# Decay rows spread by TensorE instead of through HBM, and each recurrence's last chunk closed ahead of the next projection

### What does this kernel compute?

```python
def _gated_delta_rule(q, k, v, beta, g):
    q = _l2norm(q) * (dk ** -0.5)
    k = _l2norm(k)
    qc, kc, vc = _to_chunks(q), _to_chunks(k), _to_chunks(v)
    bc = _to_chunks_s(beta)
    G = jnp.cumsum(_to_chunks_s(g), axis=-1)
    ...
    decay = jnp.where(causal, jnp.exp(jnp.where(causal, diff, 0.0)), 0.0)    # diff[i, j] = G[i] - G[j]
    kb = kc * bc[..., None]
    a_kk = jnp.einsum('nbhid,nbhjd->nbhij', kb, kc) * decay
    lhs = jnp.eye(CHUNK, dtype=jnp.float32) + jnp.tril(a_kk, -1)
    rhs = jnp.concatenate([vc * bc[..., None], kb * jnp.exp(G)[..., None]], axis=-1)
    sol = lax.linalg.triangular_solve(lhs, rhs, left_side=True, lower=True, unit_diagonal=True)
    u, w = sol[..., :dv], sol[..., dv:]
    a_qk = jnp.einsum('nbhid,nbhjd->nbhij', qc, kc) * decay
    ...
    def step(S, inp):
        u_n, w_n, aqk_n, qd_n, kd_n, gl_n = inp
        v_new = u_n - jnp.einsum('bhcd,bhde->bhce', w_n, S)
        o = jnp.einsum('bhcd,bhde->bhce', qd_n, S) + jnp.einsum('bhij,bhje->bhie', aqk_n, v_new)
        S = S * gl_n[..., None, None] + jnp.einsum('bhcd,bhce->bhde', kd_n, v_new)
        return S, o
    ...

def second_block(x, ...):
        h = _rmsnorm(x, norm1[l])
        ...   # h @ w_in, split into columns; q, k, v through a 4-wide causal convolution and silu
        ...   # o_a = _gated_delta_rule(...), o_b = _hgrn2_recurrence(...), each RMS-normed and gated
        y_a = ... @ w_branch_a[l]
        y_b = ... @ w_branch_b[l]
        mix = jax.nn.sigmoid(g_a) * y_a + jax.nn.sigmoid(g_b) * y_b
        x = x + mix @ w_out[l]
        h2 = _rmsnorm(x, norm2[l])
        x = x + _peer(h2, w_pq[l], sub_keys[l], expert_u[l], expert_v[l])
    return _rmsnorm(x, final_norm)
```

### What was edited?

Three things are done. The decay rows (`rowG`, the cumulated log decay, and `rows`, beta) are no longer written to HBM and read back on all 128 partitions in two transfers. Instead TensorE spreads one head's row at a time into PSUM bank 7, by a matmul with a selector, behind tiles 8 to 23; VectorE reads the bank in the step beside the same tile and gives it back by `bc_taken`. The sums of a recurrence's last chunk, which TensorE made behind the first tile of the gate projection, are made ahead of it, the barrier is a full `meet` in place of `through`, and ScalarE takes the inverse root of that chunk before the first tile. The eight slices of the low part, copied back in one run in the last chunk, are copied two in each chunk, from the first on.

```diff
--- before.py
+++ after.py
@@ -121,7 +121,6 @@
 
         low_rest = nc.dram_tensor("low_rest", [P, DT, SEQ], F32, kind="Internal")
         h_rest = nc.dram_tensor("h_rest", [P, DT, SEQ], F32, kind="Internal")
-        row_copy = nc.dram_tensor("decay_rows", [2, TT, H, P], F32, kind="Internal")
         scratch = nc.dram_tensor("toeplitz_rows", [H, TOE], F32, kind="Internal")
 
         ps = ctx.enter_context(nc.psum_tensor("ps", [P, 8, 512], F32))
@@ -288,8 +287,8 @@
         conv_done = sem("conv_done")
         silu_done = sem("silu_done")
         s = {name: sem(name) for name in (
-            "rows_out", "rows_in", "l2_sq", "l2_sum", "l2_rstd", "l2_done", "small_mm", "row_act", "row_dve", "rowT_ready",
-            "rowT_taken", "bc_ready", "bc_taken", "glast_taken", "dec_set", "dec_exp", "kk_ready", "kk_taken",
+            "l2_sq", "l2_sum", "l2_rstd", "l2_done", "small_mm", "row_act", "row_dve", "rowT_ready",
+            "rowT_taken", "bc_ready", "bc_taken", "glast_taken", "dec_exp", "kk_ready", "kk_taken",
             "tr_ready", "tr_taken", "inv_first", "inv_set", "inv_t", "inv_t_taken", "inv_x", "inv_x_taken", "inv_mask",
             "uw_ready", "uw_taken", "ks_ready", "vnew_ready", "kv_ready", "os_ready", "o_taken", "state_ready",
             "lev_diff", "lev_exp", "lev_k", "lev_q", "lev_mm", "lev_taken", "lev_block", "hb_dve", "hb_act",
@@ -684,6 +683,13 @@
                     last = mm(ps[:, 3 + j, :], ones, normr[:, 4 * (q % 2) + j, :], start=True, stop=True)
                 last.then_inc(s["l2_sum"], 1)
 
+            def spread(src, hd, bc):
+                if bc == 0:
+                    pe.wait_ge(s["glast_taken"], 1)
+                else:
+                    pe.wait_ge(s["bc_taken"], bc)
+                mm(ps[:, 7, :], sel[0:H, hd, :], src[0:H, :], start=True, stop=True).then_inc(s["bc_ready"], 1)
+
             turned = 0
 
             def turn_group(source, bank, after=2):
@@ -707,6 +713,10 @@
                     last_decays()
                 if n in (6, 10, 14, 18):
                     sum_heads((n - 6) // 4)
+                if 8 <= n < 16:
+                    spread(rowG, n - 8, n - 8)
+                if n >= 16:
+                    spread(rows, n - 16, n - 8)
                 if n in (21, 22):
                     pe.wait_ge(s["l2_rstd"], 4)
                     pe.wait_ge(silu_done, 20)
@@ -770,7 +780,7 @@
                 if g >= 2:
                     pe.wait_ge(s["uw_taken"], g - 1)
                 if g >= 4:
-                    pe.wait_ge(s["bc_taken"], g - 3)
+                    pe.wait_ge(s["bc_taken"], 2 * H + g - 3)
                 mm(ps[:, 4 + g % 4, :], sel[0:H, g, :], rowE[0:H, :], start=True, stop=True).then_inc(s["bc_ready"], 1)
                 for j in range(4):
                     mm(ps[:, g % 2, j * P:(j + 1) * P], grp(XT, g, j), grp(VB, g, j), start=True, stop=True)
@@ -819,16 +829,9 @@
                         last = mm(ps[:, 2 + g, j * P:(j + 1) * P], vnew[:, hd, :] if c else U[:, 0, hd, :], AT[:, c, hd, :],
                                   start=j == 0 and not c, stop=j == 3)
                     last.then_inc(s["os_ready"], 1)
-            def last_chunk(done):
-
-                def after(n):
-                    if n == 0:
-                        sum_chunk(done, NC - 1)
-                return after
-
-            through(10)
-            pe.wait_ge(s["o_taken"], 2 * NC)
-            project(8, (hi2, parts(7)), SEQ, True, last_chunk(4))
+            sum_chunk(4, NC - 1)
+            meet(pe, 10)
+            project(8, (hi2, parts(7)), SEQ, True)
             through(11)
             project(8, (parts(3), parts(4)), SEQ, True)
             project(8, (hi2, parts(7)), SEQ)
@@ -904,9 +907,9 @@
                     last.then_inc(s["os_ready"], 1)
                 if c:
                     sum_chunk(4 + NC, c - 1)
-            through(15)
-            pe.wait_ge(s["o_taken"], 4 * NC)
-            project(8, (hi2, parts(6)), SEQ, True, last_chunk(4 + NC))
+            sum_chunk(4 + NC, NC - 1)
+            meet(pe, 15)
+            project(8, (hi2, parts(6)), SEQ, True)
             through(16)
             project(8, (parts(5), parts(3)), SEQ, True)
             project(8, (hi2, parts(6)), SEQ)
@@ -1280,14 +1283,6 @@
                     act.wait_ge(s["row_dve"], 3)
                     fn(rowE[0:H, :], rowG[0:H, :], ACT.Exp)
                     fn(rows[64:64 + H, :], rowX[0:H, :], ACT.Exp).then_inc(s["row_act"], 1)
-                    for i, row in enumerate((rowG, rows)):
-                        act.dma_start(row_copy.ap()[i].rearrange("t h i -> h t i"),
-                                      row[0:H, :].rearrange("h (t i) -> h t i", i=P)).then_inc(s["rows_out"], 16)
-                if n == 4:
-                    act.wait_ge(s["rows_out"], 32)
-                    for i, target in enumerate((DEC, blocks(5))):
-                        act.dma_start(target, bass.AP(row_copy, i * H * SEQ, [[0, P], [H * P, TT], [P, H], [1, P]])
-                                      ).then_inc(s["rows_in"], 16)
                 if n == 5:
                     act.wait_ge(s["rowT_ready"], 1)
                     fn(rowT[:, :, :], ps[:, 7, :].rearrange("p (t r) -> p t r", r=P), ACT.Copy).then_inc(s["rowT_taken"], 1)
@@ -1296,7 +1291,7 @@
                     fn(glast[:, :, :], ps[:, 7, 0:H * NC].rearrange("p (h c) -> p h c", c=NC), ACT.Copy
                        ).then_inc(s["glast_taken"], 1)
                 if n == 16:
-                    act.wait_ge(s["dec_set"], H)
+                    act.wait_ge(s["bc_taken"], H)
                     for t in range(TT):
                         fn(DEC[:, t], DEC[:, t], ACT.Exp).then_inc(s["dec_exp"], 1)
                 if n in (4, 8, 12, 16):
@@ -1373,21 +1368,21 @@
                         act.wait_ge(s["os_ready"], done + 2 * c + g + 1)
                         fn(OT[:, 4 * g:4 * g + 4, cs], ps[:, 2 + g, :].rearrange("p (j i) -> p j i", i=C),
                            ACT.Copy).then_inc(s["o_taken"], 1)
-                    if c == NC - 1:
-                        for k in range(DT):
-                            low_part_back(low, k)
                     act.wait_ge(s["o_taken"], done + 2 * c + 2)
                     fn(normr[:, :, cs], OT[:, :, cs], ACT.Square).then_inc(s["l2_sq"], 1)
                     if c:
                         chunk_root(roots, c - 1)
+                    low_part_back(low, 2 * c)
+                    low_part_back(low, 2 * c + 1)
 
             act.dma_start(tokens(7), low_rest.ap()).then_inc(low_moved, 16)
             OA = tokens(8)
             normr = region(B[2], 8, SEQ)
             outputs(OA, 0, 4, 7)
             meet(act, 10)
-
-            def gates_of(name, func, full=None, hi=None, roots=None):
+            chunk_root(4, NC - 1)
+
+            def gates_of(name, func, full=None, hi=None):
 
 
                 for n in range(8 + (full is not None)):
@@ -1397,8 +1392,6 @@
                     if n == 8:
                         break
                     tile()
-                    if n == 0 and roots is not None:
-                        chunk_root(roots, NC - 1)
                     at = TILE[name] + n
                     if n >= 2:
                         act.wait_ge(evac, at - 1)
@@ -1409,7 +1402,7 @@
                     tile()
                     fn(target[:, n, :], ps[:, bank_of(name, n), :], func).then_inc(evac, 1)
 
-            gates_of("a_gate", ACT.Silu, OA, parts(3), 4)
+            gates_of("a_gate", ACT.Silu, OA, parts(3))
             meet(act, 11)
             YA = tokens(0)
             copies_of("branch_a", YA)
@@ -1468,7 +1461,8 @@
             normr = region(B[4], 8, SEQ)
             outputs(OBt, 2 * NC, 4 + NC, 6)
             meet(act, 15)
-            gates_of("b_gate", ACT.Sigmoid, OBt, parts(5), 4 + NC)
+            chunk_root(4 + NC, NC - 1)
+            gates_of("b_gate", ACT.Sigmoid, OBt, parts(5))
             meet(act, 16)
             copies_of("branch_b", YA)
             gates_of("g_b", ACT.Sigmoid, tokens(1), parts(2))
@@ -1719,15 +1713,17 @@
                 if 8 <= n < 16:
                     hd = n - 8
                     dve.wait_ge(s["rowT_taken"], 1)
-                    dve.wait_ge(s["rows_in"], 32)
+                    dve.wait_ge(s["bc_ready"], hd + 1)
                     for t in range(TT):
-                        last = v.scalar_tensor_tensor(DEC[:, t, hd, :], DEC[:, t, hd, :], rowT[:, t, 96 + hd:97 + hd],
+                        last = v.scalar_tensor_tensor(DEC[:, t, hd, :], ps[:, 7, t * P:(t + 1) * P], rowT[:, t, 96 + hd:97 + hd],
                                                       const("decay_causal"), ALU.add, ALU.min)
-                    last.then_inc(s["dec_set"], 1)
+                    last.then_inc(s["bc_taken"], 1)
                 if n >= 16:
                     hd = n - 16
                     dve.wait_ge(s["dec_exp"], TT)
```

(6 more changed lines are left out.)

### What does the profiler show before the change?

How to read it: one execution, slowest core, us unless ns; L and a number is a source line. 1 busy time by engine, 2 the same in 40 slices (tenths; PEclk the granted TensorE clock), 3 DMA queues, 4 the chain that set the end, 5 groups by cost and what they waited for, 6 DMA issues and landing times.

```text
span 3218.1 us, 31120 instructions
## 1 busy us (share of the span) xinstructions
PE 2775.1 (86%) x11146; PEld 1838.0 (57%) x11146; DVE 1810.7 (56%) x3673; ACT 865.6 (27%) x1477; POOL 1086.9 (34%) x722
## 2 busy tenths in 40 slices
PE   5989899999898998999899989887877777777776
PEld 3866668886677986878778654433333333333322
DVE  2047143301576643247943267788777777777765
ACT  3245332223576125233463321100100010001000
POOL 2310234443000002444424345444444444444442
PEclk9999899999998999999999999999999999999999
DMA  3200122222420001221122279999999999999997
GB/s 119 79 27 1 53 72 92 97 98 85 158 77 29 1 27 48 96 92 53 49 90 92 85 279 370 393 421 421 422 410 421 403 409 419 418 414 418 420 421 318
DMA packets 115531, 675.54 MB, mean 210 GB/s; under 512 B 16264, under 2 KB 17608, under 8 KB 48976
## 3 DMA queue, kind: packets, MB, share of 16 engines
q0 software_dynamic: 73728, 536.90, 40.7%
q1 hardware_dynamic: 31536, 114.83, 10.6%
q10 hardware_dynamic: 10144, 22.19, 2.0%
HBM read 667.52 MB, written 6.36 MB: 209 GB/s over the span
## 4 chain that ended last, share of the span: by engine, by line
PE 32%; issue 27%; DMA 20%; DVE 13%; POOL 5%; ACT 3%; ACTq 0%; POOLq 0%; DVEq 0%
DMA arena<-in_experts,arena 20%; PE ps L1024 6%; PE ps L431 6%; PE ps L432 6%; PE ps L433 6%; POOL ring_r L2099 5%; DVE arena L2066 4%; PE ps L997 3%; DVE arena L2074 1%; DVE arena L1902 1%; PE ps L600 1%; PE ps L572 1%; POOL arena L2134 1%; DVE arena L1901 1%; DVE arena L1884 1%
## 5 line engine op out<-in xcount | busy, mean ns | idle before, releaser
L2099 POOL TENSOR_TENSOR ring_r<-ring,w_hi 128x1024 fp32r<-128x1024 f32 x191 | 471.8, 2471 | 1339.6 <-ACT w_hi L1047 1215.7
L1024 PE MATMUL ps<-arena 128*128 128x512 f32 x1440 | 699.7, 635 | 199.9 <-DVE arena L2074 199.5
L2134 POOL DMA_INDIRECT arena<-in_experts,arena x502 | 559.9, 1115 | 692.4 <-PE ps L1024 480.9
L1024 PEld LDWEIGHTS ps<-arena 128*128 128x128 f32 x1440 | 276.8, 201 | 617.9 <-DVE arena L2074 321.0
L2066 DVE SCALAR_TENSOR_TENSOR arena<-arena,ring 128x1024 f32<-128x1024 f32 x384 | 465.1, 1223 | 184.2 <-DMA arena<-in_experts,arena 181.7
L431 PE MATMUL ps<-n_hi,w_hi 128*128 128x512 f32 (+1 forms) x1264 | 510.3, 404 | 45.9 <-DVE low L1554 19.0
L433 PE MATMUL ps<-n_hi,ring_r 128*128 128x512 f32 (+1 forms) x1264 | 494.0, 391 | 0.0
L432 PE MATMUL ps<-slot_r,w_hi 128*128 128x512 f32 x896 | 355.5, 397 | 0.0
L1525 ACT ACTIVATE hgel<-hdot 128x2 f32<-128x2 f32 x256 | 52.0, 203 | 1126.1 <-DVE arena L2066 1126.1
L1047 ACT ACTIVATE w_hi<-ring 128x1024 fp32r<-128x1024 f32 x175 | 184.9, 1057 | 566.4 <-PE ps L433 554.5
L431 PEld LDWEIGHTS ps<-n_hi,w_hi 128*128 128x128 f32 x1264 | 240.6, 190 | 119.7 <-issue 46.0
(11 more groups left out here) (332 smaller groups left out, 3969.6 us busy)
## 6 DMA issues: line engine op xcount, KB each, us to landing
ring<-in_weights SPq DMA_DIRECT2D x215, 512.0 KB, 3.5
arena<-in_experts,arena POOLq DMA_INDIRECT x502, 13.0
arena<-decay_rows ACTq DMA_DIRECT2D x2, 2048.0 KB, 11.0
arena<-low_rest ACTq DMA_DIRECT2D x2, 2048.0 KB, 11.6
h_all<-in_xT ACTq DMA_DIRECT2D x1, 2112.0 KB, 16.2
h_rest<-h_all ACTq DMA_DIRECT2D x1, 2048.0 KB, 7.5
low_rest<-slot_r ACTq DMA_DIRECT2D x1, 2048.0 KB, 7.4
h_all<-h_rest ACTq DMA_DIRECT2D x1, 2048.0 KB, 8.6
```

Source lines behind the costliest of these rows:

```text
L1024: last = mm(ps[:, yb + half, :], diag[:, j, :], rows_of[j][:, D + half * 512:D + half * 512 + 512], start=False, stop=False)
L2099: g_.tensor_tensor(ring_r[:, n % RING], ring[:, n % RING], w_hi[:, n % PAIR].bitcast(F32), ALU.subtract).then_inc(w_ready, 1)
L2134: g_.indirect_dma_start(rows, None, experts, bass.IndirectOffsetOnAxis(ap=idxu[:, t, col:col + 1], axis=0)).then_inc(landed, 16)
```

### How fast was the old version?

| | value |
|---|---|
| median of 3 runs | 3219.93 us |
| lowest and highest | 3216.04 and 3220.24 us |
| profiled execution, its own time | 3219.93 us |
| its span in the trace | 3218.1 us |
| PE busy | 2775.1 us (86%) |
| PEld busy | 1838.0 us (57%) |
| DVE busy | 1810.7 us (56%) |
| ACT busy | 865.6 us (27%) |
| POOL busy | 1086.9 us (34%) |

### What was predicted before the run?

The prediction took the kernel to be bound, where the change acts, by TensorE's order of work. It summed 3220 + 19 (convolution stage) + 2 (first recurrence) + 8 (second) = 3249 us, shaded to 3246, range 3230 to 3260.

### What happened to the run time?

The kernel now needs 1.4% more time.

The changed kernel takes 3264.23 us (median of 4 runs, 3260.37 to 3268.43) against 3219.72 us before (also of 4 runs): 44.5 us slower, ratio 1.0141, 95% interval 1.0124 to 1.0158. The forecast was 3246 us in a range of 3230 to 3260: the way was right, the size was not.

The account below looks back on a forecast made before the run.

Parts of the forecast that it names:

- the price of a spread: Convolution stage: 16 added matmuls of 512 columns, 0.45 us each, cost 7 us on a full engine.
- The handover: Convolution stage: TensorE must wait for VectorE's step beside the previous tile; about 3 us for each of four groups, 12 us.
- The removed transfers: Convolution stage: the two transfers that go away were waited for by nobody the trace shows.
- The ends of the recurrences: Behind the recurrences: 2 us more in the first, about 8 us in the second.
- the last sums: First recurrence: they come 4.3 us earlier, at about 1238.2, and take 2.6 us, before barrier and first tile.
- the 8 us: Second recurrence: 2 to 3 us for the order, 6 us because ScalarE waits for the low part in the first chunk.
- shaded: Whole kernel: the summed forecast of 3249 us was lowered to 3246 us.

### Why was the prediction right in direction and too small?

**Main cause.** The change is slower because it puts work and waits onto TensorE, the engine that sets the pace there. Spreading the decay rows by TensorE costs 27 us when it is done alone (3247.77 against 3220.7 us), closing the recurrences ahead of the gate projections 16 us when that is done alone (3236.68 us); together 43 of the 44.5 us. Of the 27 us, 17 remain when the 16 spreading matmuls are issued with nobody reading their bank (3237.53 us; 13.8 us in the convolution stage of its trace). So the matmuls themselves are half to two thirds of what the spreading costs, and their handover to VectorE is the rest.

**The step that failed: the price of a spread.** The prediction read eight records of 512 columns in 3.59 us as eight matmuls, 0.45 us each, and set 7 us for 16 spreads. The code issues four matmuls there: in float32 each one is two records. With that count the same row gives 0.90 us for a matmul and 14 us for sixteen. In the changed kernel a spread moves the next tile's first matmul by 1.15 us where nothing is waited for (1.38 us from a tile's last matmul to the next tile's first, 0.23 us within a tile). With the matmuls alone TensorE's busy time rose by 18.1 us and the stage by 13.8 us, as 4 us fell into existing gaps. The term was half of what the stage shows, or less.

The Trainium skill, page "FP8 and Floating Point Precision", section "TensorE Precision Notes", says that a true float32 product takes four passes through the array. The trace agrees as far as it can show it: two records for each float32 matmul, each longer (0.59 us) than a record of the rounded kind (0.39 us), and 0.86 us from one float32 matmul to the next against 0.23 us, 3.7 times as much.

**The handover came near its 12 us, by waits that were smaller and a cost that was not foreseen.** It was put at about 3 us for each of four groups of four tiles, because bank 7 has to be emptied by VectorE before TensorE may spread the next row, and VectorE runs behind the tiles. The changed kernel's stage is 12 us longer than with the matmuls alone; by the medians the handover is worth 10 us (27 less 17). One spread in each group did wait for VectorE, as foreseen, but for 2.4, 1.1, 4.4 and 0.65 us, 8.5 in all. The longest stood behind ScalarE's four exponentials, and behind it TensorE ran at a granted clock of 0.50, its lower level, for some 5.5 us: the tenth matmul of the next tile began 5.9 us after the spread, against 3.2 us behind a spread that had not waited. That is 2.7 us more, for which the prediction had no term.

**The removed transfers gave nothing back, as said, as far as the trace shows.** The two reads of 2 MB were issued at 858.8 and 859.1 us and landed at most 13.7 us later; VectorE first used them at 894.89, and nothing waited for them. No run took them away alone.

**The ends of the recurrences were under-sized: 10 us forecast, 2 in the first and 8 in the second; the changed kernel's trace has 6.1 and 8.4, and the new end alone made the kernel 16 us longer.** The new end makes the sums of the last chunk, the barrier and ScalarE's root ahead of the gate projection, and copies the low part back two slices in each chunk. The order was seen rightly: sums, barrier and first tile stand one behind the other, where the first tile ran during ScalarE's root before. With this order alone changed, and the copies left in the last chunk, the kernel took 3232.38 us, 13 us more; it is the larger part.

In the first recurrence the last sums were to come 4.3 us earlier and the second gate tile to start 2 us later. Counted from the reload of the parked low part, the sums came 2.4 us earlier (45.2 us against 47.6) and the second tile started 6.2 us later (55.4 against 49.2; the prediction had also put the old start at 1245 where the trace has 1244.05). Of the lead that is missing, 1.7 us was lost at an earlier chunk, whose sums took 3.65 us in place of 1.96 behind the same 3.09 us of idleness; they took 3.62 us too with the spreads alone, so this is not the new end's doing. The last sums took 3.75 us where 2.6 had been set, at a granted clock of 0.50 behind 6.66 us of idleness, and the first tile 6.0 us where 5.5 had been set. The kernel before had slow matmuls behind its own stop of 3.55 us as well (2.58 us for the sums, 1.42 us for the second tile's first matmul, a granted clock of 0.63 over both). How much of the loss is the overlap given up and how much the slow matmuls was not separated.

In the second recurrence the 8 us were near the mark by luck. They were 2 to 3 us for the order and 6 us for the early copies, which now wait for the parked low part. That wait came: ScalarE stood for 5.66 us. But with the copies alone moved the part behind the second reload grew by 3.3 us only (the whole kernel by 5 us, to 3225.49), and with the order alone by 6.9 us.

**The sum was also shaded** from 3249 to 3246 us with no row to stand on it. About 3 us of the 41.7 in the profiled execution lie ahead of the first changed instruction and belong to the scatter between executions.

### To carry to other kernels

Before a price is taken from a row, count in the code how many instructions made its records: here the miscount halved the price of work that went onto a nearly full engine. A handover through one small bank ties the engine that runs ahead to the slowest step of its reader, and here it cost most where that step stood behind a long piece of another engine's work. Closing a stage before the next one starts loses the overlap, and the longer stop can cost again in the matmuls that follow it at a lower granted clock.

### What did the runs show of the hardware?

A lone float32 spread with weights on 8 partitions, inside a stream of rounded matmuls, moved the second matmul behind it by 1.25 us. Four float32 matmuls in a row with weights on 128 partitions moved theirs by 3.44 us, 0.86 us each. So the single one is dearer by 0.4 us; whether that comes of standing alone or of the 8 partitions was not separated.

The sums of one chunk (two float32 matmuls, four records) took 1.96 us at a granted clock of 1.00 (2.4 GHz) and 3.75 us at 0.50 (1.2 GHz). Behind 5.9 to 10.7 us of idleness they took 3.4 to 3.75 us. Behind 3.09 us they took 1.96 us at one chunk of the kernel before (granted clock 1.00) and 3.52 us at the next (0.53), so an idle stretch of that length did not tell which level a matmul got.
